# Hybrid decoder trunk: row-wise first norm, reversed query tiles, keys doubled inside the projections, output units rounded every second step, one copy of turned probabilities

**Profiler page.** How to read it: one execution, slowest core, us unless ns; L and a number is a source line. 1 busy time by engine, 2 the same in 40 slices (tenths; PEclk the granted TensorE clock), 3 DMA queues, 4 the chain that set the end, 5 groups by cost and what they waited for, 6 DMA issues and landing times.

```text
span 1498.3 us, 22841 instructions
## 1 busy us (share of the span) xinstructions
PE 1436.6 (96%) x7760; PEld 1230.8 (82%) x7760; DVE 1188.3 (79%) x1500; ACT 1015.1 (68%) x1347; POOL 107.1 (7%) x106
## 2 busy tenths in 40 slices
PE   6989899999888899999999999999999999999998
PEld 5878799999877788888878878878878887887886
DVE  5767555544757599999889989899988898998898
ACT  4465444433564487777877777878778878777875
POOL 0470000000153010000000000000000000000010
PEclk8989999999999999999999999999999999999999
DMA  9800596455310599999999999999999999999980
GB/s 324 199 1 2 211 371 191 158 180 178 123 66 1 195 401 393 393 397 394 393 389 396 375 357 393 364 363 392 375 361 376 388 366 368 386 372 357 395 313 30
DMA packets 207464, 437.75 MB, mean 292 GB/s; under 512 B 7016, under 2 KB 55316, under 8 KB 207400
## 3 DMA queue, kind: packets, MB, share of 16 engines
q1 hardware_dynamic: 200688, 412.18, 76.0%
q0 software_dynamic: 6160, 23.26, 4.4%
q10 hardware_dynamic: 552, 1.47, 0.3%
HBM read 420.54 MB, written 16.34 MB: 292 GB/s over the span
## 4 chain that ended last, share of the span: by engine, by line
PE 64%; DVE 3%; issue 2%; ACT 1%; DVEq 0%; ACTq 0%
PE bank L1190 14%; PE bank L1188 14%; PE bank L1189 13%; PE bank L1215 6%; PE bank L1217 6%; PE bank L1216 6%; PE bank L1200 1%; ACT w_hi L1469 1%; DVE te_lo L1842 0%; PE bank L1156 0%; PE bank L1002 0%; PE bank L1005 0%; PE bank L1004 0%; DVE w_lo L1799 0%; DVE hid_lo L1914 0%
## 5 line engine op out<-in xcount | busy, mean ns | idle before, releaser
L1799 DVE TENSOR_TENSOR w_lo<-ring,w_hi 128x1024 fp32r<-128x1024 f32 x672 | 798.6, 1221 | 96.0 <-ACT w_hi L1469 81.7
L1469 ACT CAST w_hi<-ring 128x1024 fp32r<-128x1024 f32 x672 | 699.7, 1053 | 172.9 <-PE bank L1190 95.0
L1188 PE MATMUL bank<-w_hi,te_hi 128*128 128x512 f32 x896 | 353.5, 395 | 1.5 <-DVE te_lo L1842 1.2
L1190 PE MATMUL bank<-w_hi,te_lo 128*128 128x512 f32 x896 | 350.0, 391 | 0.0
L1189 PE MATMUL bank<-w_lo,te_hi 128*128 128x512 f32 x896 | 349.0, 390 | 0.0
L1188 PEld LDWEIGHTS bank<-w_hi,te_hi 128*128 128x128 f32 x896 | 168.3, 188 | 35.8 <-DVE te_lo L1842 1.4
L1190 PEld LDWEIGHTS bank<-w_hi,te_lo 128*128 128x128 f32 x896 | 168.2, 188 | 35.8
L1189 PEld LDWEIGHTS bank<-w_lo,te_hi 128*128 128x128 f32 x896 | 168.4, 188 | 34.2
L1215 PE MATMUL bank<-w_hi,hid_hi 128*128 128x512 f32 x448 | 179.2, 400 | 2.3 <-DVE hid_lo L1914 2.3
L1563 DVE TENSOR_TENSOR t_lo<-ring,t_hi 128x1024 fp32r<-128x1024 f32 (+1 forms) x87 | 102.9, 1199 | 98.1 <-ACT t_hi L1294 98.1
L1217 PE MATMUL bank<-w_hi,hid_lo 128*128 128x512 f32 x448 | 176.9, 395 | 0.0
(11 more groups left out here) (234 smaller groups left out, 1751.3 us busy)
## 6 DMA issues: line engine op xcount, KB each, us to landing
ring<-in_w_exp_gate SPq DMA_DIRECT2D x112, 1024.0 KB, 7.5
ring<-in_w_exp_up SPq DMA_DIRECT2D x112, 1024.0 KB, 7.9
ring<-in_w_exp_down SPq DMA_DIRECT2D x112, 1024.0 KB, 7.4
ring<-in_w_in SPq DMA_DIRECT2D x14, 1024.0 KB, 8.4
ring<-in_w_ffn_gate SPq DMA_DIRECT2D x11, 1024.0 KB, 11.9
ring<-in_w_ffn_up SPq DMA_DIRECT2D x11, 1024.0 KB, 11.1
x_scratch<-work POOLq DMA_DIRECT2D x2, 4352.0 KB, 27.5
ring<-in_w_out SPq DMA_DIRECT2D x8, 1024.0 KB, 5.1
```

Of the source, the lines that this page charges most:

```text
L1188: pe.matmul(o[:, :], te_hi[:, k, :], hi[:, cols], start=k == 0, stop=False)
L1190: ins = pe.matmul(o[:, :], te_lo[:, k, :], hi[:, cols], start=False, stop=k == KT - 1)
L1469: nc.scalar.copy(w_hi[:, n % SLOTS, :], unit_weights(n)).then_inc(unit_rounded, 1)
L1799: V.tensor_tensor(w_lo[:, n % SLOTS, :], unit_weights(n), w_hi[:, n % SLOTS, :].bitcast(F32), ALU.subtract).then_inc(unit_split, 1)
```

**Starting point.**

| what | value |
|---|---|
| time, median of 3 | 1504.23 us |
| profiled execution: its own time, its span | 1499.87 us, 1498.3 us |
| PE / PEld busy | 1436.6 us (96%) / 1230.8 us (82%) |
| DVE / ACT / POOL busy | 1188.3 us (79%) / 1015.1 us (68%) / 107.1 us (7%) |
| chain that ended last, PE share | 64% |
| moved over the span | 292 GB/s |

**Task.**

```python
h_res = concatenate([meta, x])                     # (272, 1024)
for l in range(2):
    h = rmsnorm(h_res, g_mix[l])
    qa, ka, va, qb, kb, vb, uc = split(h @ w_in[l])  # 512,128,128,256,256,256,256 columns
    qa, ka, qb, kb = rmsnorm of each head, with gains
    o_a = sliding_window_attention(qa, ka, va, sinks[l], table_a)   # 8 heads, 2 kv heads
    o_b = rmsnorm(diff_attention(qb, kb, vb, table_b, lam)) * (1 - lam_init)  # 4 heads
    o_c = multiscale_pool(uc, w_pool[l], pool_scale[l])
    h_res += concatenate([o_a, o_b, o_c]) @ w_out[l]
    h = rmsnorm(h_res, g_ffn[l])
    h_res += swiglu(h) if l == 0 else moe_swiglu(h)  # 2816 hidden; 8 experts of 3584
return h_res[16:]
```

**Change tried.** The first norm now works on token rows as they are loaded: VectorE and ScalarE sum squares along the rows and scale them, TensorE turns the scaled rows (three tiles ahead, the others within the first projection), ScalarE applies the gain while rounding, VectorE takes the rest. The unscaled rows are turned between projections qa2 to va0, and ScalarE copies them to X. The matmuls of the first mean square are gone. GpSimd rounds the first weight unit. The later constants and parameters are loaded behind the first weight chunk, on the same queue. The distance table's product moves into the projections. Query tiles run from the last to the first, in both layers; the keys are doubled after projection qb1; an output unit is rounded every second attention step; the turned probabilities are copied from PSUM at once, and the meta tile's zeros there are no longer filled.

```diff
-    return [META, REAL0, REAL1] if l < DEPTH - 1 else [REAL0, REAL1]
+    return [REAL1, REAL0, META] if l < DEPTH - 1 else [REAL1, REAL0]
...
+AHEAD = 3
+
+BESIDE = ["qa2", "qa3", "ka0", "va0"]
+
+
+KEYS_DOUBLED = "qb1"
...
-            slot = probs_t[:, n % 2, :]
-            ins = None
-            if META in kts:
-                ins = copy(slot[0:N_META, 0:nq], o[0:N_META, 0:nq])
-            if kts[-1] != META:
-                first = max(kts[0], REAL0)
-                ins = copy(slot[:, first * P:(kts[-1] + 1) * P], o[:, first * P:(kts[-1] + 1) * P])
-            drain(ins, ("pt", l, u))
+
+            cols = slice(kts[0] * P, (kts[-1] + 1) * P)
+            drain(copy(probs_t[:, n % 2, cols], o[:, cols]), ("pt", l, u))
...
+            def later_constants():
+                sp.dma_start(cst[:, N_FIRST_CONST:N_CONST], consts[:, N_FIRST_CONST:N_CONST]).then_inc(
+                    all_consts_loaded, 16)
+                sp.dma_start(par[:, N_FIRST:N_PARAM], params[:, N_FIRST:N_PARAM]).then_inc(params_loaded, 16)
+
             for n, chunk in enumerate(CHUNKS):
+                if n == 1:
+                    later_constants()
...
+                    if norm_no == 0 and k + AHEAD < KT:
+                        turn_scaled(k + AHEAD)
...
+            def turn_tokens(o, meta, rows, k):
+                cols = slice(k * P, (k + 1) * P)
+                pe.transpose(o[:, 0:16], meta[0:N_META, cols], ident[0:N_META, 0:N_META])
+                pe.transpose(o[:, 16:144], rows[:, 0, cols], ident)
+                return pe.transpose(o[:, 144:272], rows[:, 1, cols], ident)
+
+            def turn_scaled(k):
+                half = k // (KT // 2)
+                pe.wait_ge(meta_scaled, half + 1)
+                for t in range(2):
+                    pe.wait_ge(rows_scaled[t], half + 1)
+                close(turn_tokens(open_job(("xs", k)), unit_rows[:, 2, :], unit_rows[:, 0:2, :], k), ("xs", k))
+
             pe.wait_ge(consts_loaded, 16)
-
-            for k in range(KT):
-                key = ("xt", k)
+            for k in range(AHEAD):
+                turn_scaled(k)
+
+            def turn_two(first):
+
+                pe.wait_ge(meta_loaded, 16)
+                pe.wait_ge(x_loaded, 16)
+                for k in (first, first + 1):
+                    close(turn_tokens(open_job(("xt", k)), x_meta, x_rows, k), ("xt", k))
...
                     project(l, name)
+                    if l == 0 and name in BESIDE:
+                        turn_two(2 * BESIDE.index(name))
+                    if l == 0 and name == "qa1":
+                        pe.wait_ge(all_consts_loaded, 16)
+                        pe.wait_ge(params_loaded, 16)
                     if waiting and normed(waiting):
                         head_square(l, waiting)
                     elif waiting:
                         transpose_values(l, waiting)
+                    if l == 0 and name == "qa1":
+                        distances()
                     waiting = name if normed(name) or name in VALUES else None
-
-                drained(pe, ("z", l, "ka0"))
-                for i in range(2):
-                    key = ("kd", l, i)
-                    o = open_job(key)
-                    close(pe.matmul(o[:, 0:T], const("dup", i * P, P), k_a, start=True, stop=True), key)
+                    if name == KEYS_DOUBLED:
+                        drained(pe, ("z", l, "ka0"))
+                        for i in range(2):
+                            key = ("kd", l, i)
+                            o = open_job(key)
+                            close(pe.matmul(o[:, 0:T], const("dup", i * P, P), k_a, start=True, stop=True), key)
+
                 drained(pe, ("z", l, "kb1"))
...
+            def first_norm():
+
+                act.wait_ge(meta_summed, 1)
+                nc.scalar.activation(row_std[0:N_META, 2:3], row_sum[0:N_META, 2:3], ACT.Sqrt, bias=eps[0:N_META],
+                                     scale=1.0 / D).then_inc(meta_std, 1)
+                act.wait_ge(x_loaded, 16)
+                nc.scalar.activation(unit_rows[:, 0, :], x_rows[:, 0, :], ACT.Square,
+                                     accum_out=row_sum[:, 0:1]).then_inc(rows_summed, 1)
+                act.wait_ge(rows_summed, 2)
+                nc.scalar.activation(row_std[:, 0:2], row_sum[:, 0:2], ACT.Sqrt, bias=eps,
+                                     scale=1.0 / D).then_inc(rows_std, 1)
+                act.wait_ge(rows_inverse, 1)
+                for half in range(2):
+                    cols = slice(half * WIDE, (half + 1) * WIDE)
+                    nc.scalar.activation(unit_rows[:, 1, cols], x_rows[:, 1, cols], ACT.Copy,
+                                         scale=row_std[:, 1:2]).then_inc(rows_scaled[1], 1)
+                act.wait_ge(gains_loaded, 16)
+                for k in range(KT):
+                    o = full(act, ("xs", k))
+                    nc.scalar.activation(h_hi[0][:, k, :], o[:, 0:T], ACT.Copy,
+                                         scale=param("g_mix", k, 1)).then_inc(h_rounded, 1)
+                    if k == 1:
+
+                        act.wait_ge(unit_rounded, 1)
+                        round_unit(1)
+                round_unit(2)
+                round_unit(3)
...
+                    if l == 0 and PROJECTIONS[PROJECTIONS.index(name) - 1] in BESIDE:
+                        first = 2 * BESIDE.index(PROJECTIONS[PROJECTIONS.index(name) - 1])
+                        for k in (first, first + 1):
+                            o = full(act, ("xt", k))
+                            drain(nc.scalar.copy(X[:, k, :], o[:, 0:T]), ("xt", k))
...
-                    if n in range(1, 2 * SLOTS + 1):
-
-                        m = OUT_UNITS[l][n - 1]
+                    if n % 2 and n // 2 < 2 * SLOTS:
+
+                        m = OUT_UNITS[l][n // 2]
                         act.wait_ge(ring_full[(m // 2) % TRUNK_RING], 16 * (m // 2 // TRUNK_RING + 1))
-                        nc.scalar.copy(out_unit(l, n - 1)[0], trunk_weights(m)).then_inc(unit_rounded, 1)
+                        nc.scalar.copy(out_unit(l, n // 2)[0], trunk_weights(m)).then_inc(unit_rounded, 1)
...
-            for k in range(KT):
-                o = full(dve, ("xt", k))
-                drain(V.tensor_copy(X[:, k, :], o[:, 0:T]), ("xt", k))
...
+            def first_norm():
+                dve.wait_ge(meta_loaded, 16)
+                V.tensor_tensor_reduce(unit_rows[0:N_META, 2, :], x_meta[0:N_META, :], x_meta[0:N_META, :], 1.0, 0.0,
+                                       ALU.mult, ALU.add, row_sum[0:N_META, 2:3]).then_inc(meta_summed, 1)
+                dve.wait_ge(meta_std, 1)
+                V.reciprocal(row_std[0:N_META, 2:3], row_std[0:N_META, 2:3]).then_inc(meta_inverse, 1)
+                dve.wait_ge(meta_inverse, 1)
+                for half in range(2):
+                    cols = slice(half * WIDE, (half + 1) * WIDE)
+                    V.tensor_scalar(unit_rows[0:N_META, 2, cols], x_meta[0:N_META, cols], row_std[0:N_META, 2:3], None,
+                                    ALU.mult).then_inc(meta_scaled, 1)
+                dve.wait_ge(x_loaded, 16)
+                V.tensor_tensor_reduce(unit_rows[:, 1, :], x_rows[:, 1, :], x_rows[:, 1, :], 1.0, 0.0,
+                                       ALU.mult, ALU.add, row_sum[:, 1:2]).then_inc(rows_summed, 1)
+                dve.wait_ge(rows_std, 1)
+                V.reciprocal(row_std[:, 0:2], row_std[:, 0:2]).then_inc(rows_inverse, 1)
+                dve.wait_ge(rows_inverse, 1)
+                for half in range(2):
+                    cols = slice(half * WIDE, (half + 1) * WIDE)
+                    V.tensor_scalar(unit_rows[:, 0, cols], x_rows[:, 0, cols], row_std[:, 0:1], None,
+                                    ALU.mult).then_inc(rows_scaled[0], 1)
+                dve.wait_ge(gains_loaded, 16)
+                for k in range(KT):
+                    o = full(dve, ("xs", k))
+                    dve.wait_ge(h_rounded, k + 1)
+                    drain(V.scalar_tensor_tensor(h_lo[:, k, :], o[:, 0:T], param("g_mix", k, 1),
+                                                 h_hi[0][:, k, :].bitcast(F32), ALU.mult,
+                                                 ALU.subtract), ("xs", k))
+                    if k == 1:
+                        dve.wait_ge(unit_split, 1)
+                        split_unit(1)
+                split_unit(2)
+                split_unit(3)
...
+            pool.wait_ge(ring_full[0], 16)
+            G.tensor_copy(t_hi[:, 0, :], trunk_weights(0)).then_inc(unit_rounded, 1)
             split_unit(0)
...
-                step(G.memset(v_all[:, META, :], 0.0))
-                G.memset(probs_t[:, :, META * P:META * P + P], 0.0).then_inc(zeros_set, 1)
+                G.memset(v_all[:, META, :], 0.0).then_inc(zeros_set, 1)
```

(118 more changed lines are left out.)

1 line of the change is left out of this document (removed).

**Effect.** Change in run time: +0.39%.

The changed kernel took 1508.02 us, the median of 7 runs from 1505.66 to 1511.11; the kernel before took 1504.23 us in 7 runs beside it. The ratio, taken over all 14 runs, is 1.0039, with a 95% interval from 1.0027 to 1.0052: slightly slower, where 1491 us had been forecast. The quotient of the two medians is 1.0025; the runs of before lie in two groups, three from 1500.14 to 1501.04 us and four from 1504.23 to 1504.59, and its median falls into the upper one. All differences in this document are of 2% or less and are read by their intervals.

What follows compares the result with a forecast made beforehand. The prediction took the kernel's start to be bound by a chain and not by an engine. Its terms, 5.5 + 3.8 + 4 = 13.3 us off 1504.2, gave 1491 us, range 1483 to 1500.

Steps and rivals of the forecast that it cites:

- the one on the doubled keys: Seam between projections and scores: moving the doubled keys out of it saves 1.9 us a layer, 3.8 us for two.
- The first norm: From token load to first projection: starts about 9 us earlier, 3.5 us given back for second turning, net 5.5 us.
- The attention: Attention of both layers: rounding every second step, one copy and a short last group save 2 us each, 4 together.
- The way to slower that was named: First projections at half clock lose 9 us, late output units delaying pooling and output products 8 us: 1508 us; slower 0.05.

**Why the prediction was wrong.**

**The main cause.** The change moves the two matmuls that double the keys from the end of the fourteen projections to a place behind projection qb1. There they take two of six PSUM banks that are used in rotation, and every later job (one use of a bank) gets a bank two further on. The next two projections, kb0 and kb1, thereby meet the banks of qb0 and qb1, which VectorE gives back only at the end of their head norms, and TensorE stands still. Skipping two turns of the rotation in the kernel before, with no work changed at all, cost 18.5 us (1519.47 against 1500.97 us). Giving the doubled keys two other banks in the changed kernel, with the same instructions in the same order, brought it to 1489.91 us against 1501.19 us for the kernel before, a ratio of 0.9919; the changed kernel's own ratio to before was 1.0039, so it gained 0.0120, or 18.0 us.

**The step that failed** was the one on the doubled keys: "Inside the projections about 0.5 us of issue remains, so 1.9 us a layer". It priced the moved matmuls as work and put nothing for the banks that they take. With the rotating banks the term turned from -3.8 to +14.6 us, the distance between the changed kernel and the same kernel with the doubling put back at the end (ratios 1.0039 and 0.9942; their intervals leave 10 to 19 us, the two traces show 10.8 us up to the first expert matmul). With other banks the term comes out as a gain: the kernel with the doubling at the end took 1493.89 us and that with the doubling inside in other banks 1489.91 us, 4.0 us less, though their intervals overlap. Their traces show 2.4 us a layer gained between the projections and the scores, and 0.9 us a layer of longer projections (51.6 to 52.4 us and 46.6 to 47.6 us), nearly twice the 0.5 us put for it: 1.5 us a layer where 1.9 were foreseen.

**Where the bank waits' cost comes from.** In layer 0 TensorE was idle for 2.08 us ahead of kb0 and 3.00 us ahead of kb1; in the windows from 54 to 66 us the granted clock was 0.73 and 0.78, a mix of 1.2 and 2.4 GHz, where the kernel with the doubled keys in other banks had 1.00. Each group of three products took 0.68 us instead of 0.37 us for much of both projections. Together the projections took 8.6 us longer in layer 0 and 7.0 us longer in layer 1 than with other banks. Of these 15.6 us the two traces show 2.0 us given back before layer 1's projections, and 13.6 us left at the first expert matmul. The 18.0 us of the ratios have 14 to 23 us as their bounds; what lies between the traces and the ratios is spread between executions, and no run tells more. The 13.5 us by which layer 0's projections grew against the kernel before are these 8.6 us, 0.9 us of doubling and 4.0 us that the changed kernel with the doubling at the end also had over before.

**The first norm** was right in its mechanism, and its terms miss by about 2 us in the traces. The first product was foreseen at about 15 us, with GpSimd's split of the first weight unit as the last gate, and came at 14.36 us, just behind that split (11.41 us plus 2.34 us); the load landed at 10.29 us as foreseen, and GpSimd's rounding took 1.04 us and not 2.34. Foreseen were 9 us at the start and 3.5 us given back for turning the tokens twice, net 5.5. With the changes of the first norm alone the kernel took 1497.39 us against 1501.19 us, 3.8 us less, and its interval leaves 2.6 to 6.2 us; its last projection of layer 0 ended 3.7 us earlier than before. What was missed is the first projection itself: from its first product to the second projection, qa1, it took 6.7 us before and 8.6 us in the changed kernel, since five of the eight scaled tiles are turned inside it. Behind such a turn the next pair of products started 1.29 us after the last one, and 0.45 us after it where none stood between. The start gained 9.7 us, and 7.8 us of that were left at qa1.

**The attention** was forecast at 4 us together, 2 us a layer, for the reversed tiles, the rounding every second step and the single copy. The kernels with and without these three took 1493.89 and 1497.39 us: 3.5 us. Their intervals against before touch (0.9926 to 0.9959 and 0.9959 to 0.9983), and the three parts were not told apart. So the total is near, but the traces don't bear out 2 us in each layer: with the three parts layer 0 was 2.1 us shorter up to the next projections, and layer 1 was 0.9 us longer up to the experts. Nor did ScalarE's load thin out as foreseen: soon after layer 0's first scores it was busy for 5.77 us of 6 with them and 6.00 us without. The clock was at 1.00 there instead of 0.50, but from 100 to 112 us it was at 0.50, where without them it had been 1.00 and 0.72. What moved it was not tested.

**The way to slower that was named** was another one: the half clock in the first projections and late output units. The clock did fall, but behind the stops of 2 and 3 us that the banks made; with the first norm alone it was 1.00 from 54 to 66 us. As for the output units, TensorE had no wait for one in the attention of either layer in the changed kernel with the doubling at the end, which was 7.3 us faster than before. The time of 1508 us that was put to this way came true by chance.

Without the bank waits the terms make 3.8 + 3.5 + 4.0 = 11.3 us measured (9.8 to 14.7 by the interval) where 13.3 us were foreseen. That the kernel with the doubled keys in other banks took 1489.91 us, so near the forecast of 1491, is in part luck, as the kernel before took 1501.19 us beside it and not the 1504.2 us from which the forecast was reckoned.

The Trainium skill's page "Perfetto Trace Analysis" (section "Matmuls") advises to rotate independent groups of matmuls through different PSUM banks so that emptying one overlaps the next group. The runs here agree: shifting the rotation by two jobs, at the same number of banks, undid that overlap for two projections a layer and cost 18.5 us.

**What to carry to other kernels.**

Where buffers are handed out in rotation, a job put into the middle moves every later job to another buffer. The jobs right behind it, as many as the rotation has buffers, then follow another holder than before. Before a small piece of work is moved, write down for these jobs who held their buffer last and when it is given back. In the kernel before, kb1 took the bank of qb0 and did not wait, as the norm of qb0 ran beside the projection between them. In the changed kernel kb0 took it, one projection earlier, when root (0.49 us), inverse (1.85 us) and gain (0.50 us) of that norm were still to come. If a short job has to go into such a stretch, give it a buffer outside the rotation that is free at that time; here that brought 18.0 us.

**What the runs showed of the hardware that was not expected.**

A stop of TensorE of 2 to 3 us within otherwise dense matmuls was followed by stretches at the lower clock. In layer 0 of the changed kernel the pitch of three products went from 0.37 to 0.68 us about a microsecond after the engine had started again at 55.42 us, and was back at 0.37 us from 67.13 us on, though a second stop of 3.00 us lay between. In layer 1 the same stop ahead of kb0 came with a granted clock of 0.72 from 410 to 416 us. Not every such stop was followed by it: where only the doubling was moved in the kernel before, TensorE stood still for 2.09 us ahead of kb0 at 59.81 us and the clock stayed at 1.00 up to 66 us; it fell behind the second stop, of 3.00 us, to 0.72 from 66 to 72 us. A wait in the middle of dense matmuls can thus cost more than its length: 5.1 us of idle time in layer 0 of the changed kernel came with 8.6 us of longer projections.
